# Partition sums of the modulation: turned on VectorE in 32x32 blocks, folded on TensorE once per turn

## The edit

VectorE turns each chunk's sums in blocks of 32x32 (an instruction's transpose acts within such blocks), and reduces over the 32 turned columns of each block. What is left per chunk is, for each of four groups of 32 columns and each of three tiles, one number in each of the 128 partitions: the partial sum of one quadrant of 32 partitions. These numbers are kept for all chunks of a turn. Once per turn TensorE adds the four quadrants with a constant matrix `fold` of 128x32 (a one wherever the partition's number modulo 32 is the column's). The wait by which a buffer of sums is used again moves from `ada_done` to `ada_folded`, counted by VectorE itself. `sum_at` is spread over 24 units where it was 25.

```diff
+    t["fold"][s, s % 32] = 1.0
...
+        TURNED = [at("ada_turned0", 384, [P, 3, 4, 32], F32, mx_at + 1536)[0], at("ada_turned1", 384, [P, 3, 4, 32], F32, arow_at)[0]]
+        FOLD1, _ = at("ada_parts_first", 96, [P, 4, 24, 1])
+        FOLD2, _ = at("ada_parts_second", 192, [P, 4, 24, 2], F32, trig_at)
...
-                self.sum_at = [2 + 25 * q // (4 * self.per) for q in range(4 * self.per)]
+                self.sum_at = [2 + 24 * q // (4 * self.per) for q in range(4 * self.per)]
+                self.fold_at = 36 if name == "in1.1" else 28
...
@@ TensorE
-            def ada_sums(g, x, p):
-
-                for c in range(x.per):
-                    if p == x.sum_at[4 * c + 3] + 2:
-                        if c == 0:
-                            pe.wait_ge(mod_ready, g + x.mods)
-                        pe.wait_ge(ada_used, x.halves(g, c, 1) + 2)
-                        for t in range(ADA_TILES):
-                            for s in range(x.conds_of(g, c)):
-                                at_col = x.conds * (ADA_TILES * c + t) + s
-                                i = mm(PS[4][:, at_col:at_col + 1], x.sums[c % 2][s][:, t * P:(t + 1) * P], tab("ones")[:, 0:1],
-                                       start=True, stop=True)
-                        i.then_inc(ada_done, 1)
+            def ada_fold(g, x, p):
+
+                if p == x.fold_at:
+                    pe.wait_ge(mod_ready, g + x.mods)
+                    pe.wait_ge(ada_folded, x.folded(g, x.per - 1))
+                    n = x.conds * ADA_TILES * x.per
+                    for m in range(4):
+                        i = mm(PS[4][32 * m:32 * m + 32, 0:n], tab("fold"),
+                               x.parts[:, m, :, :].rearrange("p t s -> p (t s)")[:, 0:n], start=True, stop=True)
+                    i.then_inc(ada_done, 1)
...
@@ VectorE, sum_quarter
-                    if k == 0:
-                        dve.wait_ge(ada_done, x.done(g, c - 2))
+                    if k == 0 and x.folded(g, c) > 2:
+                        dve.wait_ge(ada_folded, x.folded(g, c) - 2)
...
@@ VectorE
+            def turn_sums(g, x, p):
+
+                for c in range(x.per):
+                    if p == x.sum_at[4 * c + 3] + 1:
+                        conds = x.conds_of(g, c)
+                        dve.wait_ge(ada_used, x.halves(g, c, 1) + 2)
+                        if conds == 2:
+                            dve.wait_ge(vector_steps, summed_at[0])
+                        if x.folded(g, c) > 1:
+                            dve.wait_ge(ada_folded, x.folded(g, c) - 1)
+                        for s in range(conds):
+                            i = dve.transpose(x.turned[s].rearrange("p t m j -> p (t m j)"), x.sums[c % 2][s][:, :])
+                        i.then_inc(ada_turned, 1)
+
+            def add_parts(g, x, p):
+
+                for c in range(x.per):
+                    if p == x.sum_at[4 * c + 3] + 1:
+                        conds = x.conds_of(g, c)
+                        dve.wait_ge(ada_turned, x.folded(g, c))
+                        if c == 0:
+                            dve.wait_ge(ada_done, x.done(g - 1))
+                        for s in range(conds):
+                            i = dve.reduce_sum(x.parts[:, :, 3 * c:3 * c + 3, s].rearrange("p m t -> p t m"), x.turned[s][:, :, :, :], AX.X)
+                        i.then_inc(ada_folded, 1)
...
@@ VectorE, a turn of a feed-forward
                             tt(RING[:, 1, 0:T], RING[:, 0, 0:T], PS[1][:, 0:T], ALU.mult).then_inc(drained[1], 1)
+                        if n_ada:
+                            turn_sums(g, ADA[name], p)
                         if more or p + 2 < 30:
                             ahead_loop(g, name, p + 2)
+                        if n_ada:
+                            add_parts(g, ADA[name], p)
...
             def mixer_sums(i):
+                turn_sums(0, ADA["in1.1"], i)
+                add_parts(0, ADA["in1.1"], i)
```

More of the change, by code:

```diff
@@ L61 @@
           ("ret_decay", 512), ("ret_key", 4), ("ret_query", 256), ("restart", 512), ("causal", 64),
-          ("inv_freq", 1), ("eps", 1), ("iota", 8), ("adapick", 2), ("tokpick", 15)]
+          ("inv_freq", 1), ("eps", 1), ("iota", 8), ("adapick", 2), ("tokpick", 15), ("fold", 32)]
 TABLE_AT = {}
@@ L168, in program @@
         AH, ah_at = at("ada_halves", 3 * 1024, [P, 2, 4, 3 * P])
-        AROW, _ = at("ada_rows", 384, [P, 3 * P])
+        AROW, arow_at = at("ada_rows", 384, [P, 3 * P])
         TAB, _ = at("tables", TABLE_W, [P, TABLE_W])
@@ L284, in program @@
         ada_done = sem("ada_done")
+        ada_turned = sem("ada_turned")
+        ada_folded = sem("ada_folded")
         split_high = sem("split_high")
@@ L443, in program, with __init__ @@
         class AdaTurns:
-            def __init__(self, name, chunks, tiles, mods, first):
+            def __init__(self, name, chunks, tiles, mods, first, dones, folds):
                 turns, _, self.n = FFN[name] if name in FFN else (1, SEQ, 24)
@@ L451, in __init__ @@
                 self.per, self.n_turns = self.n // ADA_TILES, turns
-                self.copied = IN_CHUNKS
-                self.sum_at = [2 + 25 * q // (4 * self.per) for q in range(4 * self.per)]
+                self.copied, self.dones, self.folds = IN_CHUNKS, dones, folds
+                self.sum_at = [2 + 24 * q // (4 * self.per) for q in range(4 * self.per)]
                 self.load_at = [0 if q < 2 else self.sum_at[2 * q - 3] + 1 for q in range(2 * self.per)]
-                self.first_block, self.sums = self.conds == 1, SUMS
+                self.first_block, self.sums, self.turned = self.conds == 1, SUMS, TURNED
+                self.parts = FOLD1 if self.first_block else FOLD2
+                self.fold_at = 36 if name == "in1.1" else 28
                 if name == "in1.1":
                     self.sums = [[RAW[:, i, 2048:2048 + ADA_COLS]] for i in range(2)]
+                    self.turned = [RAW[:, 2, 2048:2048 + ADA_COLS].rearrange("p (t m j) -> p t m j", t=3, m=4)]
                     self.sum_at = [2 + q + (q >= 20) for q in range(4 * self.per)]
@@ L480, in halves, with folded, done @@
                 return g * (2 * self.per) + (2 * (self.chunks + c) + h + 1)
-            def done(self, g, c):
-                return g * self.per + (4 + self.chunks + c + 1)
+            def folded(self, g, c):
+                return self.folds + g * self.per + c + 1
+            def done(self, g):
+                return self.dones + g + 1
         in_view = a["ada_w"][0][:, 15 * P:48 * P].rearrange("(h k p) (c n) -> c h p k n", p=P, k=4, n=ADA_COLS)
-        ADA, _chunks, _tiles, _mods, _first = {}, IN_CHUNKS, 48, 2, 0
+        ADA, _chunks, _tiles, _mods, _first, _dones, _folds = {}, IN_CHUNKS, 48, 2, 0, 4 + IN_CHUNKS, 0
         for _n in ("ffn1.0", "in1.1", "ffn1.1", "ffna.0", "ffnb.0", "ffna.1"):
-            x = ADA[_n] = AdaTurns(_n, _chunks, _tiles, _mods, _first)
+            x = ADA[_n] = AdaTurns(_n, _chunks, _tiles, _mods, _first, _dones, _folds)
+            _dones += x.n_turns
+            _folds += 0 if _n == MOE else x.n_turns * x.per
             _chunks += x.n_turns * x.per
@@ L953, in ffn @@
                         if n_ada:
-                            ada_sums(g, ADA[name], p)
+                            ada_fold(g, ADA[name], p)
                         if name == "ffnb.1" and g == turns - 1 and p > 2 * GT:
@@ L1187, in out1 @@
                 if layer:
-                    ada_sums(0, ADA["in1.1"], 29)
-                    ada_sums(0, ADA["in1.1"], 30)
+                    ada_fold(0, ADA["in1.1"], 29)
+                    ada_fold(0, ADA["in1.1"], 30)
                 for m in range(2, KT):
@@ L1195, in out1 @@
                     if layer:
-                        ada_sums(0, ADA["in1.1"], 29 + m)
+                        ada_fold(0, ADA["in1.1"], 29 + m)
             def out_phase(name, T):
@@ L1393, in _ @@
                     if layer and i < 28:
-                        ada_sums(0, ADA["in1.1"], i)
+                        ada_fold(0, ADA["in1.1"], i)
                     if i in extra:
@@ L1397, in _ @@
                 if layer:
-                    ada_sums(0, ADA["in1.1"], 28)
+                    ada_fold(0, ADA["in1.1"], 28)
                 posted(27)
@@ L1728, in copy_ada @@
                     act.wait_ge(ada_used, x.halves(n, 0, 1) + 2)
-                    act.wait_ge(ada_done, x.done(n, -1))
+                    act.wait_ge(ada_done, x.done(n - 1))
                     act.activation(AROW[:, :], PS[7][:, 0:ADA_COLS], ACT.Copy).then_inc(ada_copied, 1)
@@ L2249, in sum_quarter @@
                             summed_at[s] = steps[0]
+            turned_steps = [0]
+            def turn_sums(g, x, p):
[20 more added lines that the diff above has]
+                        i.then_inc(ada_folded, 1)
             def ffn(name, gate, scales=None):
@@ L2259, in add_modulation @@
                     x = ADA[name]
```

(6 more changed lines are left out.)

## What the kernel has to compute

```python
mod = (cond @ ada_w[layer] + ada_b[layer])[:, None, :]          # first stack, 1024 -> 6*1024
sh1, sc1, g1, sh2, sc2, g2 = jnp.split(mod, 6, axis=-1)
...
ml = jnp.split((jax.nn.silu(c) @ w_ada[i] + b_ada[i])[:, None, :], N_MOD, axis=-1)      # second stack, 1024 -> 9*1024
mc = jnp.split(jax.nn.silu(c_ctx) @ w_ada[i] + b_ada[i], N_MOD, axis=-1)
...
xl = xl + 0.5 * g1l * swiglu_2(modulate(rmsnorm(xl, norm_w[0]), sh1l, sc1l), w_ffn1_in, w_ffn1_out)
```

## Baseline

| | |
|---|---|
| time, median of 3 runs | 3001.05 us (2995.84 to 3003.23) |
| span of the profiled execution | 3001.2 us |
| TensorE products busy | 2880.9 us (96%), 17454 instructions |
| TensorE weight loads busy | 2493.1 us (83%) |
| VectorE busy | 1824.3 us (61%), 2924 instructions |
| ScalarE busy | 1153.6 us (38%) |
| mean granted TensorE clock | 0.975 |
| share of TensorE in the chain that ended last | 85% (VectorE 6%, ScalarE 3%, DMA 3%) |

### Profiler output for the unedited kernel

The page is one execution under the profiler, slowest core; times in us unless marked ns, Lnnn a source line. Parts: engine busy times, 40 slices in busy tenths (PEclk is TensorE's granted clock), DMA queues, the critical chain, the costliest instruction groups (busy, mean ns, idle before and its releaser), DMA issues.

```text
span 3001.2 us, 42837 instructions
## 1 busy us (share of the span) xinstructions
PE 2880.9 (96%) x17454; PEld 2493.1 (83%) x17454; DVE 1824.3 (61%) x2924; ACT 1153.6 (38%) x1649; POOL 0.2 (0%) x4
## 2 busy tenths in 40 slices
PE   6999999989999999899999999999999999998999
PEld 5889998879998766688888867888888888897999
DVE  4657778655556556577576555654556745566655
ACT  3345443443434444432222344422223222245544
POOL 0000000000000000000000000000000000000000
PEclk9999999979999999899999999999999999999999
DMA  9738766467767778455463221353534546532564
GB/s 312 257 118 239 231 207 215 134 168 207 232 176 279 303 268 303 144 168 189 116 189 120 60 85 43 113 161 92 146 121 134 184 122 178 165 81 78 157 187 135
DMA packets 557035, 511.41 MB, mean 170 GB/s; under 512 B 14308, under 2 KB 533543, under 8 KB 556711
## 3 DMA queue, kind: packets, MB, share of 16 engines
q1 hardware_dynamic: 477350, 390.56, 42.1%
q10 hardware_dynamic: 79488, 118.11, 12.3%
HBM read 507.57 MB, written 1.05 MB: 169 GB/s over the span
## 4 chain that ended last, share of the span: by engine, by line
PE 85%; DVE 6%; ACT 3%; DMA 3%; issue 2%; SPq 1%; ACTq 0%; DVEq 0%
PE bank L762 24%; PE bank L763 23%; PE bank L764 23%; PE bank L1081 3%; DMA weights_raw<-in_moe_w 2%; PE bank L974 2%; DVE ring L2184 1%; DVE hn_split L2190 1%; PE bank L1030 1%; PE bank L790 1%; PE bank L1032 1%; PE bank L1031 1%; DVE weights_split L2131 1%; ACT weights_split L1609 1%; DVE weights_split L2360 1%
## 5 line engine op out<-in xcount | busy, mean ns | idle before, releaser
L762 PE MATMUL bank<-hn_split,weights_split 128*128 128x256 f32 (+1 forms) x3096 | 1029.6, 333 | 43.9 <-DVE weights_split L2131 19.0
L763 PE MATMUL bank<-hn_split,weights_split 128*128 128x256 f32 (+1 forms) x3096 | 1012.1, 327 | 0.0
L764 PE MATMUL bank<-hn_split,weights_split 128*128 128x256 f32 (+1 forms) x3096 | 1011.8, 327 | 0.0
L2131 DVE TENSOR_TENSOR weights_split<-weights_raw,weights_split 128x1024 fp32r<-128x1024 f32 (+2 forms) x520 | 673.2, 1295 | 229.8 <-ACT weights_split L1609 228.8
L1609 ACT ACTIVATE weights_split<-weights_raw 128x1024 fp32r<-128x1024 f32 (+2 forms) x520 | 577.6, 1112 | 562.2 <-PE bank L764 522.3
L762 PEld LDWEIGHTS bank<-hn_split,weights_split 128*128 128x128 f32 x3096 | 600.1, 194 | 114.8 <-issue 47.0
L763 PEld LDWEIGHTS bank<-hn_split,weights_split 128*128 128x128 f32 x3096 | 600.7, 194 | 47.1 <-issue 1.9
L764 PEld LDWEIGHTS bank<-hn_split,weights_split 128*128 128x128 f32 x3096 | 600.1, 194 | 46.8
L762 PE MATMUL bank<-hidden_split,weights_split 128*128 128x256 f32 (+1 forms) x1177 | 388.4, 330 | 0.0
L764 PE MATMUL bank<-hidden_split,weights_split 128*128 128x256 f32 (+1 forms) x1177 | 385.7, 328 | 0.0
L763 PE MATMUL bank<-hidden_split,weights_split 128*128 128x256 f32 (+1 forms) x1177 | 385.6, 328 | 0.0
(11 more groups left out here) (415 smaller groups left out, 2794.5 us busy)
## 6 DMA issues: line engine op xcount, KB each, us to landing
weights_raw<-in_w_ffn_in SPq DMA_DIRECT2D x176, 512.0 KB, 5.2
ada_halves<-in_w_ada ACTq DMA_DIRECT2D x96, 768.0 KB, 4.8
weights_raw<-in_moe_w SPq DMA_DIRECT2D x80, 704.0 KB, 6.7
ada_halves<-in_ada_w ACTq DMA_DIRECT2D x54, 768.0 KB, 4.8
weights_raw<-in_moe_w SPq DMA_DIRECT2D x66, 512.0 KB, 5.4
weights_raw<-in_w_in SPq DMA_DIRECT2D x60, 512.0 KB, 5.5
expert_down<-in_moe_w SPq DMA_DIRECT2D x25, 1024.0 KB, 5.6
weights_raw<-in_w_ffn_out SPq DMA_DIRECT2D x32, 768.0 KB, 4.8
```

Source lines behind the costliest of these rows:

```text
L762: mm(ps, wh, xh, start=first, stop=False)
L763: mm(ps, wh, xl, start=False, stop=False)
L764: return mm(ps, wl, xh, start=False, stop=last)
L2131: tt(split_view(slot, 1, kts, n), raw, split_view(slot, 0, kts, n).bitcast(F32), ALU.subtract)\
```

## A guess before measuring

The prediction took TensorE to set the pace, busy 199.99 of 200 us. From 3001 us it took 58 for removed records, added 9 for folding products and 5 for late splits: 2957 us, between 2942 and 2982.

## Timing with the edit

Run time went down by 1.5%.

The changed kernel takes 2951.45 us, median of 4 runs (2947.63 to 2958.93), against 3001.18 us, median of 4 runs before (2995.84 to 3003.23): 49.7 us less. The ratio is 0.9846, with a 95% interval of 0.9831 to 0.9861.

What follows compares the result with a forecast made beforehand.

Steps and rivals of the forecast that it cites:

- the prediction's reading: Column sums on TensorE: 12 records take 1.35 us, 0.113 us each, so removing 516 records saves 58 us, all on the path.
- The folding products: TensorE, four products in each of nine turns: 72 added records at an estimated 0.12 us each, 9 us.
- VectorE's new work: 86 transposes and 86 reductions over 128x384 on VectorE, at 0.45 to 0.6 us each, add 80 to 100 us.
- off the path: Dense stages: the passes add some 16 us per 200 us, leaving VectorE at about 75%, with room left.
- late weight splits: Transposes ahead of the next weights' split sometimes delay it, above all in stages with 256 tokens; 5 us allowed.
- The way by which it could have ended slower: VectorE passes at twice the plain 0.414 us or worse delay weight splits by over 50 us: about 3015 us; slower 0.06.

## Review

### Why the prediction was right

The main cause of the 49.7 us: 516 TensorE instructions, the two records of each of 258 products of a 128x128 stationary block with one column of ones, left a stream in which TensorE set the pace, and each gave back its step of about 0.113 us, 58 us for all of them; only the 48 in the second layer's mixer gave nothing. That was the prediction's reading, made from one gap in the timeline. Leaving out 340 of these records of the kernel before and nothing else, with VectorE's work and all waits kept, made it 38.3 us faster (2999.25 to 2960.94 us), 0.113 us a record. Putting all of them back beside everything new brought the time to 3002.73 us, 51.3 us over that of the changed kernel. The predicted 2957 us missed the measured 2951.45 by 5.6 us.

The step is the weight load's, not the product's: one column streams, 128 are loaded, and the loads start 0.11 us apart. The Trainium skill, "TensorE: Matmul & The Clock Gate", section "LDWEIGHTS (loading the stationary operand)", gives a load about P/1.2 ns for P columns, whatever the number of rows: 107 ns for 128 columns. The trace agrees with that as a spacing, 0.11 us inside a group and 0.113 us with the group's edges, while the load's own row shows up to 0.192 us. Products with as many as 48 moving columns but only 32 stationary ones are far cheaper than those with one and 128 (next paragraph), which the product's own streaming would not give. No run varied the stationary block alone.

The folding products were the term that was sized worst. The prediction took 0.12 us a record, 9 us for 72 records. Measured, a group of eight delays what follows by 0.42 us, 9 x 0.42 = 3.8 us in the run. It had carried the step of a 128-column load over to a 32-column load. By the same section of the Trainium skill, eight loads of 32 columns one after another are 8 x 27 = 213 ns, an estimate. The trace does not bear that out: the next product starts 0.22 us behind the first of the group, but the eight loads all start within 0.05 us and overlap, so the likeness of the two numbers explains nothing.

VectorE's new work was priced right. 0.45 to 0.6 us a pass was said; transposes took 0.560 to 0.571 us and reductions 0.544 to 0.555 us over 128x384. The transpose and the reduction thus cost less than the multiply-add over the same array (0.613 us). The Trainium skill, "VectorE: DVE Perf Modes", section "Rules for kernel authors", calls the reduction the slowest VectorE operation; here it is not.

That this work would be off the path was right in the feed-forwards and wrong in the mixer. With transposes and reductions left out, the second stack's first feed-forward took 369.91 us, with them 369.92, though VectorE was busy 300.26 us of it, 81% where the prediction had said about 75%. The prediction allowed 5 us for late weight splits, above all where a unit has 256 tokens. Both the first feed-forward and the mixer are such stages. The first feed-forward lost nothing (199.44 us with and without the passes), the second layer's mixer 3.7 us: 174.08 us before, 174.63 after, 170.90 with the passes left out. In its output projection VectorE also splits weights, adds squares and residuals and sums the modulation in every unit, 3.04 us against TensorE's 2.9, and one transpose and reduction more, 1.07 us, lengthened it by 1.04 us. Before the change the two engines were level there (12.2 us each for four units), which is the likely reason, not a tested one, that the 48 records that left the mixer's TensorE gave back only 3.2 us even with VectorE's passes left out, where 48 x 0.113 less one fold's 0.42 would be 5.0. For the stage as a whole this account is shown only in part: of the 3.7 us, 1.04 lie where it was read, 1.04 in the stretch before, where the granted clock was lower too, and 1.6 earlier in the stage.

The sum with the measured terms: 58.3 from the records, less 3.8 for the folds, less what the mixer did not give back, 48 x 0.113 - 0.42 + 0.55 = 5.6 us, makes 48.9 us; the medians differ by 49.7. The prediction's own terms make 44. Nearly all of the difference is the folds, priced 5.2 us too high. The allowance of 5 us came close to the 5.6, and that was luck in part: it was a guess with no row behind it, and it was meant for late weight splits, while of the 5.6 us 3.7 are the passes in one stage and the other 1.9 are saving that the mixer did not give back even without them.

The way by which it could have ended slower, passes at twice the plain one (0.414 us) that hold up the splits everywhere, did not come about: the passes took 1.3 to 1.4 times the plain one, and the one stage in which they are seen to have held anything up cost 3.7 us.

### What to carry to other kernels

A product with a single moving column cost the load of its stationary block here, not its arithmetic; in a stream that TensorE bounds, count such instructions, take the step between starts from the timeline (not the duration), and the saving is the one times the other. Whether that work is free on an engine at 80% of its time cannot be read from the share: a stage at 81% took 28 us of extra work for nothing, with a stretch of 35.9 us in which VectorE had no pause, while another at 82% gave up the whole of its saving. What told them apart is the work of both engines for the same few units in a row, in each part of a stage: 94.71 us of VectorE to 100 of TensorE in the first, 13.2 to 11.5 in the second. Where VectorE needs more than TensorE, keeping the old form there would be the thing to weigh; here that was not tried, and by the traces (174.08 us before, 174.63 after) it would be worth about half a microsecond.

### What the runs showed that was not expected

- Four products of a 128x32 stationary block, writing to four different quadrants of one bank, are eight records whose loads, 0.106 to 0.109 us each, all start within 0.05 us. The next product starts 0.22 us behind the first of them where they have 48 moving columns, and 0.19 us where they have 24 (2034.52 to 2034.71 us in the trace after).
- In the mixer the 48 records put back on TensorE cost nothing (174.63 us without, 174.16 with), and VectorE's 7.9 us taken away gave 3.7. In the output projection the sum over the 128 partitions was on the chain in either form, once over TensorE, once over VectorE.
- The untouched experts stage differed by up to 6.8 us between five single traces (644.82 to 651.57 us), more than any of the side effects sought here. Effects of a few us can only be read stage by stage, and there with care: with and without VectorE's passes two stages came out the same to 0.01 us, but another 1.3 us apart the wrong way (364.74 and 366.04 us), with one trace each.
